# A larger weight ring and a new load order in a one-layer decoder on eight cores

## The diff under test

Two permanent ring places are added behind the six; the room comes from a smaller scratch for GpSimd's dynamic DMA and from small tensors that now share bytes with dead ones. Five regions are lent for a while: q_n, q_m, hi0, hi1 and mem_hi. Whoever first writes such a region waits for the last slot that was lent it. LOAD_ORDER is new, ties between places go to the one that is lent for the shortest time, and the outputs 0 and 1 go from GpSimd to SyncE, ahead of the load of d1.14. The list ORDER is written anew, grouped by engine, with the same slots in the same sequence.

```diff
 LOAD_ORDER = """
-    gains first.0 piece.0 piece.1 first.1 piece.2 piece.3 xs.1 x.1 x.2 xs.2 xs.6 smalls xs.3 x.3 qa.2 qa.0 xs.4
-    qa.1 x.4 x.5 xs.5 qa.5 xs.7 qa.4 qa.3 x.6 x.7 uk.0 cm.0 qa.7 o0.2 qa.6 o0.0 cm.3 cm.1 cm.2 cm.7 cm.4 uq.1 o1.0
-    cm.5 cm.6 m.4 m.2 o1.2 o1.1 o1.3 mem.0 mem.2 uq.0 uv.0 causal o0.4 mem.1 o0.3 mem.3 o0.1 m.0 m.1 m.6 o1.5 o1.4
-    m.7 o0.5 m.3 o1.6 mem.4 o0.6 mem.5 o1.7 o0.7 m.5 mem.6 gu0.0 gu0.1 mem.7
+    gains first.0 piece.0 piece.1 first.1 piece.2 piece.3 xs.1 x.1 x.2 xs.2 cm.0 qa.3 x.3 xs.3 qa.1 xs.4 qa.0 qa.5
+    x.4 x.5 qa.4 xs.5 qa.2 xs.6 qa.6 x.6 smalls cm.7 x.7 o1.0 xs.7 uk.0 o1.3 qa.7 cm.4 cm.1 cm.3 o0.0 cm.5 o1.4
+    mem.2 cm.2 cm.6 o1.2 o0.1 o0.2 mem.0 uq.1 o0.3 o1.1 uq.0 mem.1 uv.0 m.5 mem.3 m.7 causal m.0 o1.5 gu0.0 o0.6 m.1
+    gu0.1 o0.5 m.2 gu0.2 o0.4 m.3 o1.6 m.6 mem.4 m.4 gu0.3 mem.5 gu0.4 mem.6 o0.7 o1.7 mem.7
 """
...
+RING_PLACES = (29, 30)
+
+LENT_PLACES = {"ang": 24, "win": 25, "k_r": 26, "ckv": 27, "k_n": 9, "c_turned": 10, "k_m": 28,
+               "q_n": 31, "q_m": 32, "hi0": 33, "hi1": 34, "mem_hi": 35}
+LENT_SLOT = {"ang": ("qa", 6), "win": ("uk", 0), "k_r": ("cm", 4), "ckv": ("cm", 2), "k_n": ("cm", 7), "c_turned": ("qa", 6), "k_m": ("m", 6),
+             "q_n": ("o0", 0), "q_m": ("uq", 0), "hi0": ("m", 0), "hi1": ("m", 0), "mem_hi": ("o1", 3)}
+LENT_FROM = {"q_n": LAST_X, "q_m": LAST_X, "hi0": LAST_C, "hi1": LAST_C, "mem_hi": LAST_OWN}
...
-    return loads
+    early = loads.index(("slot", AT["d1", 14]))
+    return loads[:early] + [("out", 0), ("out", 1)] + loads[early:]
...
-        r = min((r for r in free_after if i < until.get(r, NS)), key=lambda r: free_after[r])
+        r = min((r for r in free_after if i < until.get(r, NS)), key=lambda r: (free_after[r], until.get(r, NS)))
...
-    nc = bass.Bass("TRN2", target_bir_lowering=False)
+    nc = bass.Bass("TRN2", target_bir_lowering=False, dynamic_dma_scratch_size=1024)
...
-                elif r in C_PLACES:
+                elif r in C_PLACES or r in (LENT_PLACES["hi0"], LENT_PLACES["hi1"]):
                     sp.wait_ge(slot_done, LAST_C + 1)
+                elif r in (LENT_PLACES["q_n"], LENT_PLACES["q_m"]):
+                    sp.wait_ge(slot_done, LAST_X + 1)
+                elif r == LENT_PLACES["mem_hi"]:
+                    sp.wait_ge(slot_done, LAST_OWN + 1)
...
+            def store(n):
+                sp.wait_ge(result_made, n + 1)
+                sp.dma_start(outT[:, BC * n:BC * (n + 1)], hT[:, BC * n:BC * (n + 1)]).then_inc(out_sent, 16)
...
-                    if HI_BEFORE[i] is not None:
+                    if SLOTS[i][0] == "m":
+                        act.wait_ge(slot_done, max(HI_BEFORE[i], LENT_LAST[f"hi{HI_TILE[i]}"]) + 1)
+                    elif HI_BEFORE[i] is not None:
                         act.wait_ge(slot_done, HI_BEFORE[i] + 1)
...
-                        act.wait_ge(slot_done, LAST_OWN + 1)
+                        act.wait_ge(slot_done, max(LAST_OWN, LENT_LAST["mem_hi"]) + 1)
...
-            for n in range(2):
-                pool.wait_ge(result_made, n + 1)
-                G.dma_start(outT[:, BC * n:BC * (n + 1)], hT[:, BC * n:BC * (n + 1)]).then_inc(out_sent, 16)
-            pool.wait_ge(out_sent, 32)
```

More of the change, by code:

```diff
@@ L90 @@
 Y_PARTS = [("swa", 0, 8), ("mla", 8, 4), ("mem", 12, 4)]
[L93 to L161, removed]
@@ L162 @@
-"""
+ORDER = """slot.xs.0 slot.xs.1 slot.xs.2 slot.xs.3 slot.xs.4 slot.qa.0 slot.qa.1 slot.qa.2 slot.qa.3 slot.qa.4 slot.qa.5 slot.xs.5 sum.x.0 slot.xs.6 slot.qa.6 slot.qa.7 slot.xs.7 slot.cm.0 turn_v.0 fold.kr fold.qa slot.cm.1 slot.cm.2 sum.ckv.0 slot.cm.3 sum.q_a.0 slot.cm.4 slot.cm.5 turn_c.0 slot.cm.6 slot.cm.7 sum.k_a.0 turn_c.1 fold.cm turn_c.2 turn_c.3 scores.0 sum.k_r.0 slot.uk.0 sum.c_q.0 turn.0 scores.1 swap.0 values.0 slot.uq.0 sum.q_m.0 slot.uq.1 turn.1 fold.uq sum.k_n0.1 values.1 sum.q_n.0 slot.o0.0 sum.q_r.0 slot.o0.1 swap.1 slot.o0.2 sum.k_n1.1 scores.2 scores.3 slot.o1.0 slot.o0.3 slot.o1.1 slot.o1.2 turn.2 slot.o1.3 turn.3 mix.0 slot.uv.0 slot.m.0 slot.m.1 slot.m.2 slot.o1.4 slot.m.3 slot.o1.5 slot.o0.4 slot.o0.5 slot.m.4 slot.m.5 sum.mem.0 slot.m.6 slot.m.7 scores.4 sum.k_m.0 scores.5 sum.k_m.1 turn.4 values.4 turn.5 values.5 slot.o1.6 slot.o0.6 slot.o1.7 slot.o0.7 fold.o0 slot.gu0.0 slot.gu0.1 slot.gu0.2 fold.o1 sum.h.1
+    x_hi.0 hi.xs.0.0 x_sq.0 hi.xs.0.1 hi.xs.0.2 hi.xs.0.3 hi.xs.1.1 x_sq.1 x_sq.2 x_hi.1 hi.xs.1.0 hi.xs.2.0 hi.xs.2.1 x_hi.2 x_sq.3 hi.xs.3.0 hi.xs.3.1 x_hi.3 hi.xs.4.0 x_hi.4 x_sq.4 hi.xs.4.1 hi.xs.5.0 hi.xs.6.1 x_sq.5 x_hi.5 x_sq.6 hi.xs.5.1 x_hi.6 hi.xs.6.0 x_sq.7 hi.xs.7.0 x_hi.7 hi.xs.7.1 rstd.x lift.qa c_sq.0 sq.k_a.0 lift.kr c_sq.1 c_sq.2 sq.q_a.0 c_sq.3 hi.uk.0.0 rstd.ckv sines.0 rstd.q_a c_hi.0 c_hi.1 copy_c.0 hi.uk.0.1 lift.cm rstd.k_a copy_c.1 c_hi.2 c_hi.3 sq.c_q.0 copy_c.2 sq.k_r.0 rstd.k_r copy_c.3 exp.0 rstd.c_q copy_turned.0 sq.q_m.0 sq.k_n0.0 exp.1 mem_hi.0 sq.k_n0.1 rstd.q_m lift.uq copy_turned.1 rstd.k_n0 sq.q_n.0 y.0 sq.q_r.0 rstd.q_n sq.k_n1.0 rstd.q_r sq.k_n1.1 mem_hi.1 m_sq.0 hi.m.1.0 rstd.k_n1 m_sq.1 exp.2 exp.3 hi.m.0.0 mem_hi.2 copy_turned.2 mem_hi.3 copy_turned.3 mem_hi.4 keep_mix.0 keep_mix.1 hi.m.0.1 m_sq.2 hi.m.1.1 mem_hi.5 mem_hi.6 hi.m.2.0 m_sq.3 m_sq.4 hi.m.2.1 y.1 mem_hi.7 hi.m.3.0 m_sq.5 mem_hi.8 hi.m.3.1 hi.m.5.0 hi.m.4.0 hi.m.4.1 mem_hi.9 mem_hi.10 mem_hi.11 hi.m.5.1 mem_hi.12 m_sq.6 mem_hi.13 m_sq.7 mem_hi.14 hi.m.6.1 hi.m.6.0 hi.m.7.1 rstd.mem mem_hi.15 hi.m.7.0 sq.k_m.0 sq.k_m.1 rstd.k_m exp.4 copy_turned.4 exp.5 copy_turned.5 y.2 lift.o0 lift.o1 sq.h.0 sq.h.1 rstd.h
+    lo.xs.0.0 x_lo.0 lo.xs.0.1 lo.xs.0.2 lo.xs.0.3 x_lo.1 lo.xs.1.0 lo.xs.1.1 x_add.1 lo.xs.2.0 x_lo.2 x_add.2 own.0 lo.xs.3.0 lo.xs.2.1 x_lo.3 lo.xs.3.1 lo.xs.4.0 x_lo.4 lo.xs.4.1 x_add.3 own.1 x_add.4 x_add.5 own.2 lo.xs.6.1 lo.xs.5.0 lo.xs.5.1 x_lo.5 lo.xs.6.0 x_add.6 x_lo.6 x_add.7 x_add.8 x_lo.7 setup.0 lo.xs.7.0 lo.xs.7.1 own.3 angles.0 evac.ckv0 evac.ckv3 evac.va evac.ka evac.ckv1 evac.ckv2 c_add.1 evac.kr take.q_a c_add.2 evac.va_T c_add.3 apply.ckv lo.uk.0.1 apply.q_a lo.uk.0.0 take.c_q apply.k_a c_lo.0 c_lo.1 c_lo.2 c_lo.3 soft.0 evac.uk0 take.q_m tree.c_q.0 evac.uk1 evac.uk2 p_norm.0 cosine.0 apply.c_q apply.k_r evac.uk3 soft.1 rope.0 p_norm.1 take.q_r take.q_n apply.q_n apply.q_r rope.1 mem_lo.0 soft.2 soft.3 m_add.1 p_norm.2 mem_lo.1 lo.m.0.0 apply.q_m p_norm.3 lo.m.0.1 lo.m.1.0 mem_lo.2 mem_lo.3 mem_lo.4 lo.m.1.1 m_add.2 mem_lo.5 m_add.3 mem_lo.6 lo.m.2.0 lo.m.2.1 m_add.4 mem_lo.7 lo.m.3.0 lo.m.3.1 lo.m.4.0 m_add.5 mem_lo.8 lo.m.4.1 m_add.6 mem_lo.9 lo.m.5.0 mem_lo.10 mem_lo.11 mem_lo.12 lo.m.5.1 m_add.7 mem_lo.13 m_add.8 mem_lo.14 lo.m.6.0 lo.m.6.1 lo.m.7.1 mem_lo.15 lo.m.7.0 evac.mk0 evac.mk1 evac.mk2 evac.mk3 evac.mv0 evac.mv1 soft.4 p_norm.4 soft.5 p_norm.5 h.0 h.1 h.2 h.3 tree.h.0"""
@@ L201 @@
     11, 12, 13, (14, 15), (16, 17), 18, 19, 20, 21, 22, 23)
-LENT_PLACES = {"ang": 24, "win": 25, "k_r": 26, "ckv": 27, "k_n": 9, "c_turned": 10, "k_m": 28}
-LENT_SLOT = {"ang": ("cm", 4), "win": ("uk", 0), "k_r": ("cm", 4), "ckv": ("cm", 2), "k_n": ("cm", 7), "c_turned": ("qa", 6), "k_m": ("m", 6)}
+RING_PLACES = (29, 30)
[4 more added lines that the diff above has]
+LENT_FROM = {"q_n": LAST_X, "q_m": LAST_X, "hi0": LAST_C, "hi1": LAST_C, "mem_hi": LAST_OWN}
 LENT_UNTIL = {n: AT[LENT_SLOT[n]] for n in LENT_PLACES}
-N_PLACES = 29
+N_PLACES = 36
 def is_split(i):
@@ L235, in make_loads, with free_table @@
     loads += [("slot", i) for i in range(1, NS) if i not in named]
-    return loads
+    early = loads.index(("slot", AT["d1", 14]))
+    return loads[:early] + [("out", 0), ("out", 1)] + loads[early:]
 LOADS = make_loads()
 LOADED = [0] + [i for kind, i in LOADS if kind == "slot"]
-def make_places():
-    free_after = {r: -1 for r in list(range(N_BASE)) + list(LENT_PLACES.values())}
+def free_table():
+    free_after = {r: -1 for r in list(range(N_BASE)) + list(RING_PLACES)}
+    free_after.update({r: LENT_FROM.get(n, -1) for n, r in LENT_PLACES.items()})
     free_after.update({SWA_PLACE: after_stage("values.1"), KN_PLACE: after_stage("scores.3"),
@@ L252, in make_places @@
     free_after.update({r: LAST_MEM for r in HI_PLACES + (OWN_PLACE, X_PLACE)})
-    until = {LENT_PLACES[n]: LENT_UNTIL[n] for n in LENT_PLACES}
+    return free_after, {LENT_PLACES[n]: LENT_UNTIL[n] for n in LENT_PLACES}
+def make_places():
+    free_after, until = free_table()
     place, before, last = {}, {}, {}
     for i in LOADED:
-        r = min((r for r in free_after if i < until.get(r, NS)), key=lambda r: free_after[r])
+        r = min((r for r in free_after if i < until.get(r, NS)), key=lambda r: (free_after[r], until.get(r, NS)))
         assert free_after[r] < i
@@ L369, in build_program @@
         RING = R2 + 64 * KB
-        HI_AT_BYTE = RING + 6 * 8 * KB
+        HI_AT_BYTE = RING + 8 * 8 * KB
         OWN_AT = HI_AT_BYTE + HL * 8 * KB
@@ L399, in build_program @@
         q_m = at("q_m", [P, HM, T], R2 + 11 * KB)
-        csum, csq = at("csum", [P, S], R2), at("csq", [P, S], R2 + 2 * KB)
```

(39 more changed lines are left out.)

## The program it belongs to

```python
for l in range(DEPTH):                       # DEPTH 1, 512 tokens, width 2048, float32
    hn = rms_norm(h, attn_norm_g[l])
    proj = hn @ w_in[l]
    q_a, k_a, v_a, c_q, c_kv, k_r, q_m = jnp.split(proj, IN_SPLITS, axis=-1)
...
    y_a = swa_sink_attention(q_a, k_a, v_a, positions, swa_sinks[l])     # window 128, sinks
...
    q_b = (rms_norm(c_q, mla_cq_norm_g[l]) @ w_uq[l]).reshape(...)
    kv_b = (rms_norm(c_kv, mla_ckv_norm_g[l]) @ w_ukv[l]).reshape(...)
...
    y_b = mla_causal_attention(q_nope, q_rope, k_nope, k_rope, v_b)      # 4 heads, causal
...
    kv_m = (rms_norm(mem, mem_norm_g[l]) @ w_mem_kv[l]).reshape(...)     # 256 memory rows
...
    y_m = memory_cross_attention(q_m, k_m, v_m)
    h = h + jnp.concatenate([y_a, y_b, y_m], axis=-1) @ w_out[l]
    fn = rms_norm(h, ffn_norm_g[l])
    h = h + (jax.nn.silu(fn @ w_gate[l]) * (fn @ w_up[l])) @ w_down[l]
```

## Baseline

| what | value |
|---|---|
| time, median of 3 runs | 636.06 us (633.91 to 667.32) |
| span of the profiled execution, slowest core | 652.5 us (cores 639.8 to 652.5) |
| busy: TensorE, VectorE, ScalarE | 536.8, 143.1, 123.1 us |
| DMA | 198.80 MB, mean 305 GB/s |
| TensorE waits for w_gate_up, w_down | 29.9, 47.2 us |
| w_gate_up load, issue to landing | 32.0 us |

### Profiler output for the unedited kernel

How to read it: one execution, slowest core, us unless ns; L and a number is a source line. 1 busy time by engine, 2 the same in 40 slices (tenths; PEclk the granted TensorE clock), 3 DMA queues, 4 the chain that set the end, 5 groups by cost and what they waited for, 6 DMA issues and landing times.

```text
span 652.5 us, 6763 instructions; the slowest of 8 cores (639.8 to 652.5 us)
## 1 busy us (share of the span) xinstructions
PE 536.8 (82%) x2280; PEld 256.1 (39%) x2280; DVE 143.1 (22%) x272; ACT 123.1 (19%) x214; POOL 7.1 (1%) x30
## 2 busy tenths in 40 slices
PE   2999999999899999578999999966666757665556
PEld 1886665473258778322333333321211211111112
DVE  2553463564334273211000000000000000000000
ACT  4432323735324252211000000000000000000000
POOL 2000000000000000000000000000000000000000
PEclk9888888998899888697888888899999998999999
DMA  7989997919882898899999999999999999999995
GB/s 228 281 287 324 330 342 274 318 61 298 284 304 81 239 331 316 279 331 345 347 334 338 332 351 339 338 346 327 345 345 345 339 326 343 335 325 346 334 318 181
DMA packets 32241, 198.80 MB, mean 305 GB/s; under 512 B 4240, under 2 KB 4880, under 8 KB 10320
## 3 DMA queue, kind: packets, MB, share of 16 engines
q1 hardware_dynamic: 32112, 198.11, 90.8%
q0 software_dynamic: 96, 0.26, 0.1%
HBM read 197.83 MB, written 0.52 MB: 304 GB/s over the span
## 4 chain that ended last, share of the span: by engine, by line
PE 53%; SPq 34%; DMA 8%; issue 2%; ACT 1%; DVE 1%; DVEq 0%; ACTq 0%
SPq L575 34%; PE bank L766 25%; DMA raw<-w_down 5%; PE bank L647 5%; PE bank L649 5%; PE bank L648 5%; DMA raw<-w_out 1%; PE bank L685 1%; PE bank L686 1%; PE bank L687 1%; PE bank L848 1%; DMA x_sb<-xT 1%; PE bank L823 1%; PE bank L862 1%; PE bank L711 1%
## 5 line engine op out<-in xcount | busy, mean ns | idle before, releaser
L766 PE MATMUL bank<-raw,hg 128*64 128x512 f32 x704 | 182.4, 670 | 31.9 <-DMA raw<-w_gate_up 29.9
L766 PE MATMUL bank<-raw,hid 128*64 128x512 f32 x352 | 87.6, 609 | 48.1 <-DMA raw<-w_down 47.2
L766 PEld LDWEIGHTS bank<-raw,hg 128*64 128x64 f32 x704 | 54.7, 150 | 150.2 <-issue 150.1
L1091 ACT ACTIVATE lifted<-bank 128x512 f32<-128x512 f32 (+1 forms) x19 | 11.1, 591 | 323.2 <-PE bank L766 323.2
L766 PEld LDWEIGHTS bank<-raw,hid 128*64 128x64 f32 x352 | 25.9, 137 | 108.4 <-issue 108.4
L1294 DVE TENSOR_TENSOR w_lo<-raw,w_hi 128x1024 fp32r<-128x1024 f32 (+3 forms) x36 | 37.4, 1046 | 60.6 <-ACT w_hi L995 60.6
L647 PE MATMUL bank<-xg_hi,w_hi 128*128 128x512 f32 (+1 forms) x96 | 38.5, 401 | 12.9 <-DVE xg_lo L1327 12.9
L1417 DVE TENSOR_TENSOR silu_sb<-bank,rstd_x 128x256 f32<-128x256 f32 x11 | 4.7, 425 | 197.8 <-PE bank L823 197.8
L995 ACT ACTIVATE w_hi<-raw 128x1024 fp32r<-128x1024 f32 (+3 forms) x36 | 32.8, 931 | 62.9 <-PE bank L712 28.9
L649 PE MATMUL bank<-xg_hi,w_lo 128*128 128x512 f32 (+1 forms) x96 | 37.6, 391 | 0.0
L766 PE MATMUL bank<-raw,y_sb 128*64 128x512 f32 x128 | 35.0, 696 | 3.1 <-DMA raw<-w_out 2.2
(11 more groups left out here) (211 smaller groups left out, 467.7 us busy)
## 6 DMA issues: line engine op xcount, KB each, us to landing
raw<-w_gate_up SPq DMA_DIRECT2D x88, 1024.0 KB, 32.0
raw<-w_down SPq DMA_DIRECT2D x41, 1024.0 KB, 34.4
raw<-w_own SPq DMA_DIRECT2D x16, 1024.0 KB, 16.5
raw<-w_out SPq DMA_DIRECT2D x16, 1024.0 KB, 9.6
raw<-w_mem SPq DMA_DIRECT2D x8, 1024.0 KB, 8.4
raw<-w_x SPq DMA_DIRECT2D x7, 832.0 KB, 13.4
x_sb<-xT SPq DMA_DIRECT2D x7, 512.0 KB, 10.0
raw<-w_down SPq DMA_DIRECT2D x12, 256.0 KB, 17.7
```

The costliest lines, as they stand in the source:

```text
L766: last = mm(bank[BANK[name]][half * T:(half + 1) * T, 0:width], x[:, c], w[:, o:o + width], start=c == 2 * parts[0], stop=c == 2 * parts[- ...
L1091: A.activation(lifted[:, (n - 1) % 2, 0:w], bank[BANK[i]][:, 0:w], ACT.Copy).then_inc(lift_done, 1)
```

## Forecast, written ahead of the run

From about 375 us TensorE waits for weights at 340 GB/s, so megabytes still to come set the end. The sum 636.1 - 9.2 + 1 = 627.9 us gave a forecast of 627.5 us, range 620 to 636 us.

## Measured

New time over old: 1.0064, so slower.

The changed kernel takes 638.96 us (median of 20 runs, 636.29 to 663.11), the kernel before 636.1 us in the same comparison. The ratio is 1.0064 with a 95% interval of 1.0050 to 1.0079: slower by 0.6%, where 1.4% faster was forecast. The profiled execution of the changed kernel has a span of 638.1 us and a mean granted clock of 0.97. Some executions of every kernel run at a lower clock and take longer, as the one traced in front of the prediction did (652.5 us, 0.90), and the ratios leave them out.

A forecast was written before the change was run, and what follows sets the result against it.

The forecast's parts named there:

- The end is set by how many megabytes are still to come when the stream becomes unbroken.: From about 375 us TensorE waits for weights at 340 GB/s, so the change pays only where transfers idle.
- Three blocks of 3.08 us each more ahead of mem.7, 9.2 us less at the end.: Load order ahead of mem.7: gu0.2, gu0.3 and gu0.4 come earlier, 3.08 us each, taking 9.2 us off the end.
- The idle time at 125 to 150 us is filled too.: Transfers at 125 to 150 us: idle time filled, but that work is given back at mem.7, whose time TensorE sets.
- I put 1 us on m.0's path: Splits of w_mem into w_hi wait for the last lent block, ahead of rstd and exp on ScalarE: 1 us.
- The forecast's way to a slower kernel: ScalarE waits at a late-emptied lent place; m.0 to m.3 slip over 10 us, shifting mem.7 and stream: about 640 us.
- The front taken as bound by TensorE: Before 120 us: the prediction mentions no TensorE wait for loads and gives no size.
- Two permanent places as room: Ring places: the added places can hold the blocks moved ahead of mem.4 and mem.7; no separate size given.
- under 1 us: Moved outputs lie in the DMA-bound tail and should cost or bring under 1 us.

## Afterwards

### Why the prediction was wrong

The main cause of the outcome is the new load order. It loads cm.2, a block of the input projection (w_own) that TensorE needs near 104 us, too late. With cm.2, 30.75 MiB have been loaded and not 25.5 MiB. Ahead of it stand four blocks of w_out (o1.0, o1.3, o0.0, o1.4; before there were two), which TensorE needs from about 150 us on, and the blocks cm.7, cm.4 and cm.5, which it takes after cm.2. From 60 to 120 us the transfers run at 331 to 334 GB/s with a DMA share of 0.99 to 1.00, so each block in front of another is a delay of the other. TensorE waits 5.9 us for w_own (mean of 8 cores; 0.8 before). With the four blocks of w_out (and the memory rows mem.2) put behind cm.6 in the list, no core waits for w_own, and the kernel took 0.9949 of the time before (interval 0.9918 to 0.9980), where the whole change takes 1.0064 to 1.0070. Loading cm.2 ahead of cm.7, cm.4 and cm.5 instead was not tried.

- *"The end is set by how many megabytes are still to come when the stream becomes unbroken."* This held. Up to 270 us the transfers were idle for 31.4 us before and 36.1 us after, and the mean span of the cores went from 634.7 to 639.3 us: 4.7 and 4.6 us.

- *Three blocks of 3.08 us each more ahead of mem.7, 9.2 us less at the end.* This step, the term of -9.2 us, failed. It took for granted that TensorE finishes m.3 (the memory keys and values), which lets SyncE issue the last memory rows, mem.7, at the same time as before, and that the new places then keep the transfers fed. At full clock mem.7 was issued at 212.7 us before and at 224.8 us after (means of the cores), 12.1 us later, which is more than the three blocks are worth. The new order did fill the stretch from 180 to 240 us: 15.0 us idle became 9.5. But 4.4 us came back at 120 to 180 us and 5.3 us at 240 to 270 us. In the second of these the places are full: SyncE waits 22.8 us (before) and 23.8 us (changed) between 228 and 262 us for TensorE to free slots of w_mem. Before, the transfers issued earlier lasted over that, with 0.3 us of idle time; in the changed kernel more had been loaded by then and TensorE was 12 us later, so they ran out. How much of the 5.3 us is due to either was not separated; with the w_out blocks later, and the first memory block m.0 6 us late and not 12, the stretch was still idle for 4.7 us. That kernel gained 0.5%, so the filling does pay once no near block is late, but far less than 9.2 us.

- *"The idle time at 125 to 150 us is filled too."* It was not: from 120 to 180 us the transfers were idle for 15.5 us and not 11.1. A likely part of it, argued and not tested alone, is a price of the lent places that the forecast did not see, because SyncE pays it and not ScalarE. The load of the mask causal goes into the region q_n, which is lent to the block uq.1, so SyncE stands at it until uq.1 is used, 8.4 to 10.9 us on every core, with all loads behind it; on one core the DMA share was 0.60 from 144 to 156 us. The kernel before has no wait there. No run takes this wait out, and it cannot be the whole cause: with the w_out blocks later it lasts as long (9.2 to 10.9 us), and the transfers are idle for only 6.0 us from 120 to 180 us.

- *"I put 1 us on m.0's path"*, for the splits of w_mem into w_hi that wait for lent places. The reason was wrong and so was the size. The program that chooses places puts no block at all into hi0, hi1, mem_hi or q_m with this list, and only uq.1 into q_n, so ScalarE's waits cost nothing. The forecast's way to a slower kernel, ScalarE stuck at a lent place, did not happen; that it named a slip of over 10 us and 640 us, close to what was measured, is luck. For m.0 does start 12.3 us later, by other causes. By stage: 3.6 us up to the end of w_x (the changed kernel loads cm.0 and qa.3 ahead of x.3, a part of the input x, and TensorE waits 2 to 4 us for a split x pair on every core; before 0 to 2 us), another 7.0 us up to uk.0 (the wait for cm.2 and the slow matmuls behind it), and 1.7 us between uk.0, the first block of the latent attention, and m.0. Of the 3.6 us nothing was tried alone; with the w_out blocks put later they were still there, 3.5 us.

- *The front taken as bound by TensorE.* The prediction never asked whether TensorE would wait for its loads before 120 us. The trace that it rests on had a clock of 0.82 to 0.88 from 20 to 100 us and no wait for w_own. At full clock TensorE reaches w_own earlier, and even the kernel before waits 0.8 us for its later blocks. For cm.2 it had some 11 us in hand (there at 89 us by an estimate from bytes and rate, wanted near 100 us), and 5.25 MiB more at 331 GB/s take 16.6 us. In one execution with the changed load order the two cores at a clock of 1.00 in the front waited 5.7 and 6.7 us for w_own, and the six at 0.82 waited 0 to 2.7 us.

- *Two permanent places as room.* The forecast gave them no price of their own, only room for the new order. With the old load order and only these two places of the new ones in use, the ratio is 0.9997 (0.9972 to 1.0022): the old order left no idle stretch that they could fill, since SyncE's long stand is at mem.4, with places free. That kernel also has the outputs on SyncE, forecast at "under 1 us", and the shared small tensors, so these are free within 0.3% too, unless a gain and a loss cancel. What the places are worth with the new order was not settled.

The wait for cm.2 is a matter of bytes in one queue, not of SyncE's issue. With mem.2 alone moved behind cm.6, SyncE issued cm.2 at 78 to 87 us and not at 98.5 us, and TensorE still started on it at 109.6 us, after 5.8 us of waiting (109.7 and 5.9 us in the changed kernel, means of the cores); the time was 1.0062 of before (1.0040 to 1.0083), as for the whole change. The Trainium skill, page "DMA: Bandwidth & Descriptors", section "Queues, rings and completion order", says that on each DMA engine descriptors are consumed in ring order. The trace agrees: issuing 11 to 20 us earlier with the same bytes ahead gave no earlier landing.

### What to carry to other kernels

Where transfers run at their limit, read a load order as a list of deadlines: sum the bytes ahead of each block, divide by the rate of that stretch, and compare with the time at which TensorE wants it. Filling a later idle stretch by moving far blocks forward pays only if no near block passes its deadline, and only as far as the places hold what is loaded early: idle time that is filled in one stretch may come back in the next. Where a region is lent to a block, list everything that waits for the block to go, the queue of loads included: a stand of the queue holds back every load behind it. Do this on a trace at the full granted clock, for a throttled TensorE hides the deadlines and shows idle stretches that aren't there otherwise.

### What the runs showed of the hardware

A wait of 6 us costs TensorE more than the wait. The windows of the changed kernel across it (core 2 of a trace at full clock; columns: us, busy time and instructions of TensorE, its weight loads, VectorE, ScalarE and GpSimd, granted clock, DMA share, GB/s):

```profile
98.00:102.00 4.00, 4.00 (x21) 1.64 (x22) 2.17 (x5) 2.05 (x4) 0.00 (x0) 1.00 1.02 326
102.00:109.00 7.00, 1.44 (x8) 0.27 (x4) 2.68 (x5) 2.17 (x3) 0.00 (x0) 0.99 0.99 316
109.00:113.00 4.00, 3.57 (x9) 1.15 (x10) 0.00 (x0) 0.00 (x0) 0.00 (x0) 0.59 1.00 352
113.00:117.00 4.00, 4.00 (x14) 0.98 (x14) 1.63 (x3) 2.97 (x4) 0.00 (x0) 1.00 0.97 327
```

After the wait the granted clock of the stretch is 0.59 on average, most of it at the lower level of 1.2 GHz, and the same eight matmuls on w_own take 3.32 us where those before the wait took 1.94 us; on the eight cores they take 3.28 to 3.68 us, 1.6 us more in the mean. With 5.1 us more waiting than before (5.9 against 0.8), this makes 6.7 of the 7.0 us that the changed kernel loses between the end of w_x and uk.0. The Trainium skill, page "TensorE: Matmul & The Clock Gate", section "What's actually happening", names 1.2 GHz as the idle level of the clock and 2.4 GHz as the busy one. The trace agrees: full clock ahead of the wait and from 113 us on.

The granted clock can differ between the cores of one die within one execution, and it went by pairs of neighbours here. With the new load order and the two places used in the front only, cores 0 and 1 had 0.82 from 20 to 100 us and cores 2 and 3 of the same die 1.00. Over the whole execution cores 2 and 3 had 0.97 and took 632.5 and 641.3 us, while the six others had 0.88 to 0.94 and took 644.2 to 655.6 us.
